# Attention queries and keys projected token by token; mean squares on ScalarE; Fourier stretch and start reordered

## What was changed

`att_qk` becomes a wide phase: 128 tokens are stationary, 512 columns of weights (four heads) move, and a round fills two PSUM banks with the tokens' halves. ScalarE squares each head with the sum over its elements taken along (`accum_out`), 8 times a round, and copies the heads to `a_qk` token by token. The roots are taken on a tile of 24 and three tiles of 8 columns; GpSimd multiplies the keys by their root; TensorE turns two heads at a time back with four transposes, and ScalarE copies them out with the gain. The sums, the row sums and the spreads of the root on TensorE go, and so does VectorE's product of keys, gain and spread root.

The Fourier mix transforms the input with the modulation's scale alone (`scaled`, done behind the FFN's last units), and the root is applied as the transforms are copied out; the shift enters through its own small sums (`shift_sums`). The transforms use six banks instead of three. At the start three small transfers come first, the rest of the small ones follow on ScalarE's queue, and SyncE's queue begins with the large ones; the vectors are turned after the first five units. `ada_reduce` is one matmul of 64 columns instead of four of 16, and VectorE adds the bias in four parts.

```diff
+
+TOKEN_PHASES = {"att_qk": 0, "hi": 6, "att_v": 8}
...
-            if n in ("hi", "att_v"):
+            if n in TOKEN_PHASES:
...
-            put(QK + c + 2, "sum", c)
-            if c == 11:
-                put(QK + c + 2, "root", 0)
-        put(QK + 27, "root", 1)
-        for i, u in enumerate((23, 27, 31, 35, 39, 43, 47, 50, 51, 54, 55, 58)):
-            if i >= 6:
-                put(u, "spread", i)
-            put(u, "rope", i)
+        put(QK + 12, "root", 0)
+        for j in range(3):
+            put(QK + 16 + 4 * j, "root", 1 + j)
+        turn_at = [QK + 6 + 4 * (i // 2) + i % 2 + (4 if i >= 6 else 0) for i in range(12)]
+        rope_at = (23, 27, 31, 35, 39, 43, 47, 50, 51, 54, 55, 58)
+        for u in range(QK, HG):
+            for i in range(12):
+                if turn_at[i] == u:
+                    put(u, "turn", i)
+            for i in range(12):
+                if rope_at[i] == u:
+                    put(u, "rope", i)
...
-        a_sq = [silu_g[s // 2][:, (s % 2) * SEQ:(s % 2 + 1) * SEQ] for s in range(SLOTS)]
+        a_sq = [silu_g[t][:].rearrange("p (h d) -> p h d", h=AH) for t in range(2)]
         a_rq = square[:, 0:24]
-        a_rr = square[:, SEQ:2 * SEQ]
+        a_rk = square[:, 24:48]
+        a_ss = square[:, 64:112]
...
+        FOUR_BANKS = (4, 0, 1, 2, 3, 6)
+
+        def dft_bank(i):
+
+            return bank[FOUR_BANKS[i % 6]][:, 0:258].rearrange("p (a b) -> p a b", a=2)
+
+        def stat_bank(a):
+
+            return bank[7 if a["mode"] == "fourier" else 4]
+
         def dft_taken(i):
 
-            return (f_aed if i % 4 >= 2 else f_ae), 2 * (i // 4) + i % 2 + 1
+            zeros = 1 if i >= 12 and i % 4 < 2 else 0
+            return (f_aed if i % 4 >= 2 else f_ae), 2 * (i // 4) + i % 2 + 1 + zeros
...
-            def ada_reduce(j):
-
-                mm = pe.matmul(bank[5][:, 0:2 * DC].rearrange("p (k s) -> p k s", s=2),
-                               group_sel[:, 3 - j:7 - j, :].rearrange("p a b -> p (a b)"),
-                               ada_group[:].rearrange("p s (k j) -> p k s j", j=4)[:, :, :, j],
-                               start=(j == 0), stop=(j == 3))
-                if j == 3:
-                    mm.then_inc(ada_cols, 1)
+            def ada_reduce():
+
+                pe.matmul(bank[5][:, 0:64], group_sel[:].rearrange("p a b -> p (a b)"),
+                          ada_group[:].rearrange("p s c -> p (s c)"), start=True, stop=True).then_inc(ada_cols, 1)
...
-                            if row and 1 <= k < 5:
-                                ada_reduce(k - 1)
+                            if row and k == 1:
+                                ada_reduce()
...
-            pe.wait_ge(in_sem, 16 * n_inputs)
-            pe.transpose(bank[4][:, 0:P], rows[:, 0, :], ident[:])
-            pe.transpose(bank[4][:, P:2 * P], rows[:, 1, :], ident[:])
-            pe.transpose(bank[4][:, 2 * P:2 * P + VEC3], rows[0:VEC3, 2, :], ident[0:VEC3, 0:VEC3]).then_inc(vec_t, 1)
-            pe.wait_ge(vec_ready, 1)
+            pe.wait_ge(in_sem, 16 * n_cond)
+            pe.transpose(bank[7][:, 0:2 * DC], cond_rows[0:2 * DC, :], ident[0:2 * DC, 0:2 * DC]).then_inc(vec_t, 1)
...
             def first_unit(j, k):
@@ -804,8 +800,14 @@
 
             for j, k in first_order[:FIRST_AHEAD]:
                 first_unit(j, k)
+            pe.wait_ge(in_sem, 16 * n_inputs)
+            pe.transpose(bank[7][:, 0:P], rows[:, 0, :], ident[:])
+            pe.transpose(bank[7][:, P:2 * P], rows[:, 1, :], ident[:])
+            pe.transpose(bank[7][:, 2 * P:2 * P + VEC3], rows[0:VEC3, 2, :], ident[0:VEC3, 0:VEC3]).then_inc(vec_t, 1)
             pe.wait_ge(x_landed, 32)
             for k in range(DC):
+                if k == 3:
+                    pe.wait_ge(vec_ready, 1)
...
-                if a["n"]:
+                if a["n"] and a["mode"] != "fourier":
                     fill(2 + tiles)
...
+                def shift_sums():
+
+                    pe.wait_ge(rstd_done, a["norm"]["n"] + 1)
+                    shift = mod[:, 0, 3].rearrange("p (g c) s -> p c g s", c=2)
+                    for lc in range(2):
+                        for c in range(2):
+                            mm = pe.matmul(bank[5][:, 8 * lc:8 * lc + 8].rearrange("p (g s) -> p g s", s=2),
+                                           dft[:, c, lc * P:(lc + 1) * P], shift[:, c], start=(c == 0), stop=(c == 1))
+                    mm.then_inc(f_b, 1)
+
                 for g in range(4):
                     pe.wait_ge(plain, 4 * (g + 1))
                     for m in range(4):
                         i = 4 * g + m
-                        if i >= 3:
-                            pe.wait_ge(*dft_taken(i - 3))
+                        if i >= 6:
+                            pe.wait_ge(*dft_taken(i - 6))
+                        elif 1 <= i <= 4:
+                            pe.wait_ge(bank_free[i - 1], r0 + 1)
                         for c in range(2):
-                            mm = pe.matmul(bank[4 + i % 3][:, 0:258].rearrange("p (a b) -> p a b", a=2),
-                                           t_full[:, 2 * g + c, m * P:(m + 1) * P], half_waves(c), start=(c == 0),
-                                           stop=(c == 1))
+                            mm = pe.matmul(dft_bank(i), four_x[:, 2 * g + c, m * P:(m + 1) * P], half_waves(c),
+                                           start=(c == 0), stop=(c == 1))
                         mm.then_inc(f_a, 1)
-
-                pe.wait_ge(f_ae, 8)
-                pe.wait_ge(f_aed, 8)
+                        if i == 2:
+                            root_sum(a["norm"])
+                        if i == 8:
+                            shift_sums()
+
                 for j in range(16):
                     g, lc, st = j // 4, j // 2 % 2, j % 2
+                    if lc == 0:
+                        pe.wait_ge(*dft_taken(4 * g + 2 * st + 1))
+                    if j < 3:
+                        pe.wait_ge(*dft_taken((12, 10, 11)[j]))
...
-                def sum_(c):
-                    if c == 0:
-                        pe.wait_ge(onehot_ready, 1)
-                    if c == 12:
-                        pe.wait_ge(att["rt"], 2 * l + 1)
-                    pe.wait_ge(att["sq"], 24 * l + c + 1)
-                    if c >= 12:
-                        row_sum(c % 12, 11, 7, a_sq[c % SLOTS], att["ss"])
-                        return
-                    for t in range(2):
-                        mm = pe.matmul(bank[7][:, 2 * c + t:2 * c + t + 1], a_sq[c % SLOTS][:, t * P:(t + 1) * P],
-                                       ones[:, 0:1], start=True, stop=True)
-                    mm.then_inc(att["ss"], 1)
-
-                def spread(i):
-                    n = 6 * l + i - 6
-                    pe.wait_ge(att["rr"], 2 * (l + 1))
-                    if n:
-                        pe.wait_ge(att["tk"], n)
-                    row_spread(2 * i % 12, 6, 0, a_rr)
-                    row_spread(2 * i % 12 + 1, 6, 1, a_rr).then_inc(att["sp"], 1)
+                def turn(i):
+
+                    if i < 6:
+                        pe.wait_ge(att["v"], 2 * TOKEN_ROUNDS * l + 2 * (i // 2) + 2)
+                    else:
+                        pe.wait_ge(att["tk"], 6 * l + 2 * (i // 2 - 3) + 2)
+                    if i >= 2:
+                        pe.wait_ge(att["tr"], 12 * l + i - 1)
+                    for c in range(2):
+                        for t in range(2):
+                            tile = slice(t * P, (t + 1) * P)
+                            mm = pe.transpose(bank[6 + i % 2][:, c * SEQ + t * P:c * SEQ + (t + 1) * P],
+                                              a_qk[:, 2 * i + c, tile], ident[:])
+                    mm.then_inc(att["tt"], 1)
...
+            act.dma_start(ident[:], const["ident"]).then_inc(in_sem, 16)
+            for i, src in enumerate((A["c"][0], A["c_ctx"])):
+                act.dma_start(cond_rows[DC * i:DC * i + DC, :], src.rearrange("(r p) -> r p", p=P)).then_inc(in_sem, 16)
+            act.wait_ge(vec_t, 1)
+            act.activation(sil_c[:, :, 0], bank[7][:, 0:DC], ACT.Silu)
+            act.activation(sil_c[:, :, 1], bank[7][:, DC:2 * DC], ACT.Silu).then_inc(silc, 1)
...
+            def scaled(a, k):
+
+                act.wait_ge(*chunk_ready(a["src"], k))
+                for st in range(2):
+                    c = slice(st * SEQ, (st + 1) * SEQ)
+                    act.activation(four_x[:, k, c], x[:, k, c], ACT.Copy, scale=mod[:, 0, 4, k, st:st + 1])\
+                        .then_inc(plain, 1)
 
             def take_dft(g):
                 for i in (4 * g, 4 * g + 1):
                     act.wait_ge(f_a, i + 1)
-                    half = bank[4 + i % 3][:, 0:258].rearrange("p (a b) -> p a b", a=2)
                     for lc in range(2):
-                        e = act.copy(four_a[:, i % 4, g, lc, :, :], half[:, :, dft_rows(lc)])
```

(123 more changed lines are left out.)

124 lines of the change are left out of this document (68 added, 56 removed).

## The program it belongs to

```python
# first block, layer 0: the mixer is a Fourier mix
h = modulate(rmsnorm(t, norm_g), shift, scale)   # shift, scale: rows of silu(c) @ ada_w + ada_b
f = fft2(h.reshape(b, n, 4, 256), axes=(1, 3), norm="ortho").real
y = f.reshape(b, n, d) @ four_w + four_b

# second block, each layer: the mixer (between two half FFNs)
h = rmsnorm(x, mix_norm[l])
hq, hf, hi, hg, aq, ak, av, ga, gb = split(h @ w_in[l])    # widths 4 x 1024, 3 x 1536, 2 x 1024
q_a = silu(hq); k_a = 1 - f; v_a = hi                      # hgrn2: gated linear recurrence, 8 heads
q_b = rope(rms(heads(aq)) * qn)                            # 3 groups x 4 heads x 128
k_b = rope(rms(heads(ak)) * kn)                            # rms over the 128 elements of a head
o_b = softmax-weighted dilated_window_attention(q_b, k_b, heads(av))
x = x + (sigmoid(ga) * (o_a @ w_a) + sigmoid(gb) * (o_b @ w_b)) @ w_out[l]
```

## Baseline

| what | value |
|---|---|
| time, median of three runs | 3257.28 us |
| the profiled execution: time, span | 3256.22 us, 3254.4 us |
| TensorE busy (matmul) | 3221.7 us, 99%, 18145 matmuls |
| VectorE, ScalarE, GpSimd busy | 73%, 40%, 19% |
| granted TensorE clock | 0.998 |
| TensorE's longest wait | 9.5 us, at line 789, for the transfer of `ret_decay` |
| its second longest wait | 3.4 us in two times, line 1132, for VectorE's line 2021 |
| starts of successive matmuls of 256 columns in `att_qk` | 0.12 us apart (24 of them 2.88 us) |
| the same with 512 columns, at 53 us | 0.227 us apart |
| from sum to sum in `att_qk`, one unit and one sum | 3.31 us (column sums), 3.30 us (row sums) |
| one round of `att_qk` | 16.8 us |
| three products of 512 columns, without and with one `ada_reduce` | 0.68 us, 0.92 us |
| ScalarE's one rounding of a 512 KB tile (line 1199) | 1.09 us mean |

### One profiled run, no edit

How to read it: one execution, slowest core, us unless ns; L and a number is a source line. 1 busy time by engine, 2 the same in 40 slices (tenths; PEclk the granted TensorE clock), 3 DMA queues, 4 the chain that set the end, 5 groups by cost and what they waited for, 6 DMA issues and landing times.

```text
span 3254.4 us, 48129 instructions
## 1 busy us (share of the span) xinstructions
PE 3221.7 (99%) x18145; PEld 2793.3 (86%) x18145; DVE 2377.1 (73%) x3031; ACT 1312.8 (40%) x1757; POOL 611.5 (19%) x514
## 2 busy tenths in 40 slices
PE   8999999999999999999999999999999999999999
PEld 4888888888888888888888899989888889989988
DVE  4877856868777635455768887966888896875887
ACT  3222233212232123333536455355645545446643
POOL 2212322202321121001323230000223231000122
PEclk9999999999999999999999999999999999999999
DMA  6655514646365432334665665444666665443665
GB/s 223 205 158 169 161 48 137 199 138 188 101 187 176 136 104 85 104 100 140 196 180 161 197 183 154 129 130 140 184 191 178 195 190 161 128 130 113 194 197 149
DMA packets 820515, 507.58 MB, mean 156 GB/s; under 512 B 15093, under 2 KB 786225, under 8 KB 820337
## 3 DMA queue, kind: packets, MB, share of 16 engines
q1 hardware_dynamic: 819968, 503.74, 52.6%
q0 software_dynamic: 368, 1.38, 0.1%
HBM read 504.01 MB, written 1.05 MB: 155 GB/s over the span
## 4 chain that ended last, share of the span: by engine, by line
PE 57%; DVE 3%; ACT 0%; issue 0%; DVEq 0%; ACTq 0%
PE bank L670 17%; PE bank L668 10%; PE bank L672 5%; PE bank L673 5%; PE bank L674 5%; PE bank L667 2%; PE bank L687 2%; PE bank L689 2%; PE bank L688 2%; PE bank L1132 2%; DVE wlo_all L1537 1%; PE bank L990 1%; PE bank L1046 1%; PE bank L1051 1%; PE bank L957 0%; DVE xn_two L1627 0%
## 5 line engine op out<-in xcount | busy, mean ns | idle before, releaser
L1537 DVE TENSOR_TENSOR wlo_all<-raw,whi_all 128x1024 fp32r<-128x1024 f32 (+3 forms) x768 | 1005.8, 1312 | 470.5 <-ACT whi_all L1199 467.4
L1199 ACT CAST whi_all<-raw 128x1024 fp32r<-128x1024 f32 (+3 forms) x768 | 834.2, 1090 | 1127.7 <-PE bank L674 676.0
L672 PE MATMUL bank<-xn_two,whi_all 128*128 128x512 f32 (+1 forms) x2144 | 748.7, 349 | 3.4 <-DVE xn_two L1703 3.2
L674 PE MATMUL bank<-xn_two,wlo_all 128*128 128x512 f32 (+1 forms) x2144 | 732.3, 342 | 0.0
L673 PE MATMUL bank<-xn_two,whi_all 128*128 128x512 f32 (+1 forms) x2144 | 732.3, 342 | 0.0
L670 PE MATMUL bank<-xn_two,whi_all 128*128 128x512 f32 x1540 | 550.5, 397 | 0.0
L668 PE MATMUL bank<-xn_two,wlo_all 128*128 128x256 f32 x1760 | 456.4, 280 | 1.0 <-DVE xn_two L1703 0.8
L2178 POOL CAST h_two<-silu_g 128x256 f32 (+1 forms) x176 | 202.7, 1152 | 1340.1 <-DVE silu_g L1769 770.3
L672 PEld LDWEIGHTS bank<-xn_two,whi_all 128*128 128x128 f32 x2144 | 406.3, 189 | 50.1 <-issue 4.5
L674 PEld LDWEIGHTS bank<-xn_two,wlo_all 128*128 128x128 f32 x2144 | 405.9, 189 | 46.5
L673 PEld LDWEIGHTS bank<-xn_two,whi_all 128*128 128x128 f32 x2144 | 406.3, 190 | 45.6 <-issue 0.7
(11 more groups left out here) (322 smaller groups left out, 4570.3 us busy)
## 6 DMA issues: line engine op xcount, KB each, us to landing
raw<-in_ffn_w_in SPq DMA_DIRECT2D x176, 512.0 KB, 3.8
raw<-in_w_in SPq DMA_DIRECT2D x168, 512.0 KB, 3.8
ada_w<-in_ada_w SPq DMA_DIRECT2D x128, 512.0 KB, 4.1
raw<-in_ffn_w_gate SPq DMA_DIRECT2D x88, 512.0 KB, 3.9
raw<-in_ffn_w_up SPq DMA_DIRECT2D x88, 512.0 KB, 4.0
raw<-in_ffn_w_down SPq DMA_DIRECT2D x32, 768.0 KB, 5.1
raw<-in_ret_w_in SPq DMA_DIRECT2D x48, 512.0 KB, 3.8
raw<-in_ffn_w_out SPq DMA_DIRECT2D x32, 768.0 KB, 4.8
```

The lines of the kernel that those rows point to most:

```text
L672: pe.matmul(o, whi[s][:, k, :], hi, start=(k == 0), stop=False)
L674: return pe.matmul(o, wlo[s][:, k, :], hi, start=False, stop=(k == ks - 1))
L1199: act.copy(whi[s][:, 0:ks, :], raw[s][:, 0:ks, :]).then_inc(hi_done[s], 1)
L1537: tt(wlo[s][:, 0:ks, :], raw[s][:, 0:ks, :], whi[s][:, 0:ks, :].bitcast(F32), ALU.subtract).then_inc(lo_done[s], 1)
```

## Measured

The kernel now needs 1.0% less time.

The changed kernel takes 3224.11 us (median of four runs, 3223.26 to 3225.28) beside 3257.6 us for the kernel before (3257.18 to 3258.59): ratio 0.9897, 95% interval 0.988 to 0.9914. That is faster by 33.5 us, where 48 us were forecast, and outside the range (3198 to 3224) by a tenth of a microsecond.

What follows compares the result with a forecast made beforehand. TensorE was taken to bound the kernel (busy 99% of the span); attention 24, modulation-row reductions 11.5, Fourier stretch 6.5 and start 6 sum to 48 us, from 3257.3 to 3209 us, range 3198 to 3224 us.

Steps and rivals of the forecast that it cites:

- the attention part: Attention queries and keys, two layers: sums and spreads leave TensorE, transposes come; 26 us less TensorE time, 24 us taken.
- the start: Kernel start: TensorE waits 9.5 us for sixteen small transfers; three ahead and large ones on another queue gain 6 us.
- TensorE's work in the attention part: Attention, two layers: sums 21 us and spreads 10 removed, transposes 12 added, projection 7 less; 26 us in all.
- VectorE's slack in the attention part: Attention rounds: VectorE's 14.8 us against TensorE's about 15.3 should now and then set the pace; 24 us taken of 26.
- The way to slower: Attention: ScalarE's eight squares and two copies, with VectorE's queue, hold twelve rounds by 5 us each; about 3269 us; slower 0.02.
- The other two terms: Modulation rows: 64 reductions become 16, 11.5 us gained; Fourier stretch: 8.9 us before the first transform go, 6.5 us taken.

## Review

### Why the prediction missed: right work, wrong neighbours

The change was faster, as forecast, but by 33.5 us (3257.6 to 3224.1 us) where 48 us were said. Main cause of the shortfall: GpSimd's product of keys and root runs beside VectorE in the attention stretch and holds it up, VectorE has hardly any slack there, and TensorE waits for it. With this product left out the kernel took 3214.4 us, 9.7 us less. In the profiled executions the attention part fell 10 us short of its forecast and the start 5.5 us.

**TensorE's work in the attention part: right.** The forecast put the matmuls removed, less the transposes added, at 26 us and took 24 of them as gain. With GpSimd's product left out, the two layers gained 12.1 and 12.2 us, 24.3 together; the 1.7 us that are missing to 26 are about what the forecast had left for VectorE. A round fell from 16.8 to 15.4 us where nothing waits; 15.3 had been said. The price had been read from the starts of the matmuls: the sums were busy for 26.3 us, and by the starts they were worth 21.

**VectorE's slack in the attention part: the step that failed.** The forecast gave VectorE 14.8 us of work in a round of about 15.3 and let it cost 2 us over both layers. It cost 12: the part brought 6.8 and 7.1 us. The busy time was right (14.3 us in a level without GpSimd), and what was left out was a new neighbour. The diff gives GpSimd a product of two tiles in SBUF, released by VectorE's reciprocal and thus beside what VectorE does next, in all six places of the trace. In three levels of each layer two of VectorE's products took 2.06 and 1.95 us in place of 1.22; TensorE then waited 2.2, 1.35 and 1.35 us, and behind the first of these the granted clock fell to its lower level for about 3 us. The levels took 18.7, 17.0 and 17.0 us, and without the product 15.5, 15.9 and 16.0. The forecast does not mention GpSimd's product: the engine was idle in this stretch (0.00 us), and its new work stood in the sum at nothing, without a reason. Part of the loss is chance: the fall of the clock cost an estimated 1.6 us a layer (the two layers with the attention part alone gained 7.1 us with it and 8.7 us without), and it does not come behind every such wait.

The trace shows how the two engines hinder each other: they take turns, instruction by instruction. VectorE's rounding split ended at 2034.66 us, and GpSimd's first product, begun at 2033.66, ended at 2035.57, 0.91 us after it. VectorE's first product, begun at 2034.59, ended at 2036.65, 1.08 us after that. GpSimd's second, begun at 2035.53, ended at 2037.55, 0.90 us after that, and VectorE's second at 2038.63, again 1.08 us after. The other five places of the trace have the same lengths within 0.02 us. So each instruction reads as one that waited for the other engine's to end and then ran, in 1.08 us on VectorE, where it takes 1.22 alone, and in 0.9 us on GpSimd. How long GpSimd's product takes alone no run shows, and its spans are rough in this profile, but a sum of two tiles of the same size takes it 1.26 to 1.29 us in the changed kernel where VectorE does nothing (10 of 30 times), and 2.1 us or more where a rounding split of VectorE had begun before it:

```profile
30.57 1.26 POOL L2211 TENSOR_TENSOR sumsq<-sumsq,square 128x512 f32<-128x512 f32 x1
...
36.41 2.12 POOL L2211 TENSOR_TENSOR sumsq<-sumsq,square 128x512 f32<-128x512 f32 x1
```

The Trainium skill states the rule behind this on the page "SBUF — State Buffer", section "Who interferes with whom": a VectorE instruction with two SBUF inputs contends with a GpSimd instruction that reads SBUF, and the shared port pair is an exclusive lock. The trace agrees on both sides: 1.08 us and 0.9 us from the other's end to its own.

**A delay made by another engine costs as much.** With the same product put on ScalarE, all work done, two executions took 3224.2 and 3224.3 us and two 3229.8 and 3230.0 us. In one of the faster two VectorE's products were at 1.22 us again, but ScalarE's 2.46 us of products stood ahead of a rounded weight tile, VectorE waited 2.52 us for it, and TensorE 11.5 us in total for VectorE. With about 14.3 us of VectorE work in levels of 15.4 us, both delays reached TensorE. So freeing VectorE from GpSimd is not enough if the work then stands ahead of something that VectorE waits for.

**The way to slower.** The forecast named ScalarE's burst of eight squares at the end of a round. With one square in place of four, the waits of TensorE for VectorE stayed (9.9 us against 10.5) and the time was 3221.5 us, 2.6 us less: the burst was not the main cost, and whether any of the 2.6 us is its own stays open.

**The start: 6 us forecast, 0.5 measured, the second step that failed.** The forecast set 6 us against TensorE's wait of 9.5 us for sixteen small transfers. Two things were wrong with it. First, the three transfers that now come first make TensorE wait 6.5 us, so that only 4.4 us could be won at the first weights (7.43 in place of 11.86 us). Second, fifteen of the transfers only moved: they were issued by ScalarE after silu, the last landed at 20.4 us, TensorE waited 2.9 us for it and then turned the inputs in 4.92 us in place of 3.89. The forecast did not ask who waits for the transfers that were put second. With them on SyncE's queue behind the inputs that second wait was gone, the first FFN matmul came at 49.07 us in place of 52.15, 3.6 us ahead of the kernel before, and the kernel took 3221.1 us. Issued by ScalarE ahead of silu, they delayed silu by 3.1 us, and the first FFN matmul was at 52.58 us. The 0.5 us is itself partly bad luck: in three other profiled executions with the changed kernel's start 0.7 to 2.4 us were gained.

**The other two terms held.** Each reduction of a modulation row, one matmul in place of four, makes the stream 0.69 us shorter (11.5 us forecast, about 10.5 measured); the Fourier stretch fell from 38.19 to 30.81 us, 7.4 for 6.5. Some of what went there was slow clock: in the 8.9 us before the first transform the kernel before had a granted clock of 0.81, and the changed kernel's stays at the full level through the stretch.

**What stays open.** About 1 us net was lost to a slow clock outside the attention, in some executions only: at 863 us in the changed kernel and not in the kernel before, at 1747 us the other way round, and at 491 us the changed kernel had 6.8 us of it where the kernel before had 3.4. Why it falls at one norm and not at another with the same work, no run here tells. Whether GpSimd's product costs nothing where VectorE has slack was not tried.

### What to carry to other kernels

When work moves to an idle engine, ask beside which instructions of the others it will run, and what slack those have: 3.9 us of GpSimd work, free by its own row, cost TensorE 1 to 3 us each time. Here the second engine was busy for over nine tenths of the new length of a level, and two different delays of its in-order queue both came through; a queue with more idle time is the place to try first. When a wait for several transfers is split, ask how long the first group alone still takes, follow the second group to its own waiter, and count the issue time on the queue that they are moved to.

### What the runs showed of the hardware

- VectorE's product of two SBUF tiles (128 x 1024) took 2.06 and 1.95 us beside GpSimd's product, 1.22 alone; the rounding split begun 0.17 us before GpSimd's product stayed at 1.17 us. The two engines ended in turn, GpSimd's 0.9 us after VectorE's, VectorE's 1.08 us after GpSimd's.
- A square with its sum (128 x 128) is two instructions on ScalarE, about 0.28 and 0.20 us, one starting about 0.25 us after the last: eight of them and two copies take about 3 us of a round.
- Issuing a small transfer kept ScalarE's queue for 0.31 to 0.44 us, so fifteen took 5.8 us (6.78 to 12.61 us).
- A wait of 2.2 us of TensorE was followed by about 3 us at the lower clock in both layers of the changed kernel and in one of two with the attention part alone. Over the six traces that have such waits in the attention (2.1 to 2.2 us) it was so behind 7 of 12; with the product on ScalarE, behind neither of two. Waits of 1.35 us were never followed by it.
